# Page numbers of the cached values read into registers ahead of GpSimd's wait

## What was changed

`load_values` read one page number and issued one transfer, sixteen times over, after its wait. Now `page_numbers` reads the sixteen numbers of a pair into sixteen registers, and `load_values` issues the sixteen transfers from them. For pairs 1, 2 and 3 the reads stand ahead of the wait on `sample_pv`; for pair 0, which has no wait, they stand right ahead of the transfers. The reads for pair 2 stand behind the stores of the convolution's state.

```diff
-            def load_values(l, p):
-
-                for b in (2 * p, 2 * p + 1):
-                    for pg in range(PAGES):
-                        page = pl.value_load(pages[0:1, b * PAGES + pg:b * PAGES + pg + 1], min_val=0, max_val=POOL - 1)
-                        pl.dma_start(vpage[:, b % 2, pg, :], cache_v[ds(l * POOL + page, 1)].rearrange("a p n -> (a p) n")).then_inc(values_loaded[b % 2], 16)
+            def page_numbers(p):
+
+                return [pl.value_load(pages[0:1, n:n + 1], min_val=0, max_val=POOL - 1) for n in range(2 * p * PAGES, 2 * (p + 1) * PAGES)]
+
+            def load_values(l, numbers):
+
+                for n, page in enumerate(numbers):
+                    b2, pg = divmod(n, PAGES)
+                    pl.dma_start(vpage[:, b2, pg, :], cache_v[ds(l * POOL + page, 1)].rearrange("a p n -> (a p) n")).then_inc(values_loaded[b2], 16)
...
-                load_values(l, 0)
+                load_values(l, page_numbers(0))
...
+                numbers = page_numbers(1)
                 pl.wait_ge(sample_pv, 1)
-                load_values(l, 1)
+                load_values(l, numbers)
...
                 for p in (2, 3):
+                    numbers = page_numbers(p)
                     pl.wait_ge(sample_pv, p)
-                    load_values(l, p)
+                    load_values(l, numbers)
```

## The program it belongs to

```python
def trunk_layer(h, pos, ..., k_past, v_past, rel_bias, lam_init, w):
    h = h + 0.5 * swiglu(rmsnorm(h, w['norm_ffn1']), ...)
    z = rmsnorm(h, w['norm_mix']) @ w['w_in'] + w['b_in']
    ...
    # differential attention; the sample group has a cache
    k_all = jnp.concatenate([k_past, dk], axis=1)
    v_all = jnp.concatenate([v_past, dv], axis=1)
    attn = probs(q1, k1) - lam * probs(q2, k2)         # softmax over cache and new rows
    o = jnp.einsum('bhqk,bkhv->bqhv', attn, v_all)
    ...                                                # other branches, gates, second FFN

# for each of the DEPTH = 2 layers, DB = 8 sequences, PAST_LEN = 1024:
k_past = jnp.take(cache_k[l], page_table, axis=0).reshape(DB, PAST_LEN, 4, 64)
v_past = jnp.take(cache_v[l], page_table, axis=0).reshape(DB, PAST_LEN, 4, 64)
```

## Baseline

| | before |
|---|---|
| median of 3 runs | 2951.05 us (2950.43 to 2952.33) |
| the profiled execution | 2952.89 us, span 2951.0 us |
| TensorE matmul busy | 2861.3 us, 97% |
| VectorE busy | 2057.1 us, 70% |
| ScalarE busy | 1233.0 us, 42% |
| GpSimd busy | 121.3 us, 4% |
| chain that ended last | PE 87%, DVE 5%, issue 4%, ACT 2%, POOLq 1% |
| `vpage` transfers | 128 of 128.0 KB, median 3.3 us from issue to landing |

### Its profile

One profiled execution on the slowest core, in us unless ns is written; L12 is line 12 of the kernel. 1 busy time (PEld: TensorE's weight loads), 2 busy tenths in 40 slices (PEclk: granted clock), 3 DMA queues, 4 the chain that ended last, 5 costly groups with the idle time before them and its releaser, 6 DMA issues.

```text
span 2951.0 us, 60000 instructions
## 1 busy us (share of the span) xinstructions
PE 2861.3 (97%) x21640; PEld 2741.6 (93%) x21640; DVE 2057.1 (70%) x3666; ACT 1233.0 (42%) x2198; POOL 121.3 (4%) x219
## 2 busy tenths in 40 slices
PE   4999999999999999999999999999999999999998
PEld 4999999988889999999999999998878899999998
DVE  7888534467667678886488894346666576888855
ACT  5445423425325254544254452243352332545623
POOL 0000001230000000000000000012100000000000
PEclk9999999999999999999999999999999999999999
DMA  3222325562324312223212232446423243122232
GB/s 116 89 96 86 114 71 187 157 213 80 102 78 160 130 51 100 85 100 103 84 60 99 85 107 95 134 127 207 159 69 119 86 164 109 52 100 85 100 101 90
DMA packets 102132, 321.00 MB, mean 109 GB/s; under 512 B 13504, under 2 KB 30064, under 8 KB 100273
## 3 DMA queue, kind: packets, MB, share of 16 engines
q1 hardware_dynamic: 89424, 277.03, 27.5%
q0 software_dynamic: 12512, 41.43, 4.4%
HBM read 290.62 MB, written 29.12 MB: 108 GB/s over the span
## 4 chain that ended last, share of the span: by engine, by line
PE 87%; DVE 5%; issue 4%; ACT 2%; POOLq 1%; POOL 0%; DMA 0%; DVEq 0%; ACTq 0%
PE ps L1253 43%; PE ps L1282 33%; PE ps L1414 3%; PE ps L1265 2%; PE ps L1680 1%; PE ps L1476 1%; POOLq L586 1%; DVE Z L2235 1%; DVE w_lo L1803 1%; PE ps L1552 0%; POOL vpage L587 0%; PE ps L1576 0%; PE ps L1575 0%; ACT w_hi L738 0%; PE ps L1526 0%
## 5 line engine op out<-in xcount | busy, mean ns | idle before, releaser
L1803 DVE TENSOR_TENSOR w_lo<-w_raw,w_hi 128x1024 fp32r<-128x1024 f32 x240 | 292.5, 1223 | 367.7 <-ACT w_hi L698 364.7
L1282 PE MATMUL ps<-x_more,w_hi 128*128 128x296 f32 x2112 | 459.0, 298 | 2.3 <-DVE p_copy L1959 1.4
L1282 PE MATMUL ps<-x_hi,w_hi 128*128 128x296 f32 x1408 | 425.3, 302 | 27.6 <-ACT p_copy L802 14.9
L1282 PE MATMUL ps<-x_hi,w_lo 128*128 128x296 f32 x1408 | 424.3, 301 | 0.0
L1282 PE MATMUL ps<-x_lo,w_hi 128*128 128x296 f32 x1408 | 424.0, 301 | 0.0
L698 ACT ACTIVATE w_hi<-w_raw 128x1024 fp32r<-128x1024 f32 x224 | 234.8, 1053 | 400.7 <-PE ps L1253 198.8
L1841 DVE TENSOR_TENSOR w_lo<-w_raw,w_hi 128x512 fp32r<-128x512 f32 x445 | 300.7, 690 | 108.0 <-ACT w_hi L738 108.0
L1253 PE MATMUL ps<-x_hi,w_hi 128*128 128x296 f32 x1600 | 371.8, 314 | 1.8 <-ACT hT L1030 1.6
L1282 PEld LDWEIGHTS ps<-x_more,w_hi 128*128 128x128 f32 x2112 | 351.0, 188 | 3.5 <-DVE p_copy L1959 2.4
L1253 PE MATMUL ps<-x_lo,w_hi 128*128 128x296 f32 x1600 | 350.4, 300 | 0.0
L1253 PE MATMUL ps<-x_hi,w_lo 128*128 128x296 f32 x1600 | 350.0, 300 | 0.0
(11 more groups left out here) (351 smaller groups left out, 5093.1 us busy)
## 6 DMA issues: line engine op xcount, KB each, us to landing
w_raw<-wstream SPq DMA_DIRECT2D x420, 512.0 KB, 3.6
kpage<-cache_k SPq DMA_DIRECT2D x128, 128.0 KB, 3.0
vpage<-cache_v POOLq DMA_DIRECT2D x128, 128.0 KB, 3.3
gate_rows<-hT SPq DMA_DIRECT2D x48, 296.0 KB, 2.2
d_sg<-gate_rows SPq DMA_DIRECT2D x16, 888.0 KB, 4.7
h_rows<-hT SPq DMA_DIRECT2D x2, 1480.0 KB, 6.2
hT<-h_rows SPq DMA_DIRECT2D x2, 1480.0 KB, 6.5
hT<-h_in SPq DMA_DIRECT2D x4, 592.0 KB, 8.2
```

The lines of the kernel that those rows point to most:

```text
L1282: mm = pe.matmul(ps[:, bank, 0:HALF], wp[:, k, :], xp, start=new and k == 0 and n == 0, stop=k == KH - 1 and n == 2, skip_group_check=True)
L1803: v.tensor_tensor(w_lo[:, slot, :, :], w_raw[:, slot, :, :], w_hi[:, slot, :, :].bitcast(F32), ALU.subtract).then_inc(weights_low, 1)
```

## On the chip

New time over old: 0.9966, so close to no change.

| | before | after |
|---|---|---|
| median | 2952.33 us of 7 runs (2950.01 to 2957.3) | 2943.86 us of 7 runs (2941.97 to 2947.61) |
| the profiled execution | 2952.89 us, span 2951.0 us | 2947.61 us, span 2945.7 us |
| TensorE waits for values | 5.7 us, 2 times | 0.2 us, once |
| TensorE waits for keys | 0.3 us, once | 2.1 us, twice |

The ratio of the runs is 0.9966, 95% interval [0.9955, 0.9977]: faster by 0.34%, or 8.5 us by the medians.

What follows compares the result with a forecast made beforehand. TensorE, busy 97% of the span, was taken to bound the kernel; removing both waits and slow starts (7.6 us) and about 0.5 us of slow matmuls gave 2943 us, with 2940 to 2950.5 us for 8 times in 10.

Steps and rivals of the forecast that it cites:

- The main cause: Sample attention, each layer: GpSimd reaches pair 2 late, so TensorE waits 2.65 and 3.03 us for values; both waits go.
- The spacing of the transfers: GpSimd's value transfers of a pair: 0.7 us between issues without the number reading, instead of 1.21 us.
- The numbers of pair 2 on top: Behind the stores: about 8 us of reads hide little, eating the 8 us gained; first issue stays near 594.7 us.
- The landing: Pair 2's values, first layer: issues end near 606 us, about 3 us to land, there at 609 us.
- The margin of 4 us: Pair 2's values, first layer: there at 609 us, ahead of the 613 us at which TensorE asks for them.
- The keys of pair 3: First layer: issues end at 618.3 us, keys wanted 4 us earlier, near 622 us, and just make it.
- The sum: Both layers: waits of 2.65 + 3.03 us and slow starts, together 7.6 us, plus about 0.5 us of slow matmuls.
- the price of the slow clock: Behind both waits: slow starts (3.30 - 1.96) + (2.50 - 1.96) us, and about 0.5 us of slow matmuls behind the second.
- The rival: Issues held up, staying 1.2 us apart: TensorE waits up to 8 us longer per layer, 2967 us; chance of slower 0.10.

## Afterwards

### Why the prediction was right

**The main cause** is the one it named. TensorE waited 5.7 us for the values of pair 2, because GpSimd came to them late, behind pair 1's transfers and the stores of the convolution's state; with the change it waited 0.2 us, and the median fell from 2952.33 to 2943.86 us. The part of the change that pays is the one for pair 1: made alone it gave 2944.64 us, while the one for pairs 2 and 3 alone gave 2956.91 us, both against 2952.69 us for the kernel before. That the lateness is what counts was shown from two more sides. With nothing read ahead and only the stores moved behind pair 2, the wait at pair 2 was gone (2947.85 us, with new waits of 3.5 us at pair 3); with pair 2's numbers read twice the kernel took 2965.95 us, where the kernel before took 2953.52 us on the same chip.

**The spacing of the transfers** was put at 0.7 us without the reading of numbers. Measured: 10.4 us over fifteen intervals of pair 2, or 0.7 us. The Trainium skill says in Perfetto Trace Analysis, GPSIMD Engine Instruction, that spans of GpSimd's instructions are to be read from start to start and not by the reported duration. The trace agrees: the transfer's record is 537 ns long in both kernels, while its starts were 1.21 us apart before and 0.7 us after.

**The numbers of pair 2 on top** were put at 8 us, eating what pair 1 gains. Measured: 8.93 us of idle time ahead of its first transfer, where the kernel before had 0.36 us. The stores in front started only 6.2 us earlier, and took 1.0 us longer from the first to the last (9.8 against 8.8 us). So its first transfer came 3.3 us later than predicted (598.00 us), and the last went out at 608.4 us instead of 606 us. The landing, put at about 3 us, took longer too: the last transfer landed 5.4 us after its start, where the last one before took 2.8 us, and so the values were there near 613.9 us and not at 609 us. The median of the sixteen was 3.9 us in both kernels, so what held the last one up is not shown. The margin of 4 us that the prediction counted on was used up; 0.19 us of wait was left.

**The keys of pair 3** were said to just make it. That step failed: TensorE waited 1.16 us for them in the first layer, and 0.99 us for those of pair 2 in the second, where the kernel before waited 0.31 us. The sixteen key transfers of pair 3, as SyncE's issues and their landing show them, in the kernel after:

```profile
L506 SPq DMA_DIRECT2D kpage<-cache_k x16: 332/333/1757, 601.5 to 619.7; - x16
...
DMA to landing us min/median/max: 2.0/3.8/4.8
```

and with the change for pair 1 alone:

```profile
L506 SPq DMA_DIRECT2D kpage<-cache_k x16: 332/333/342, 600.6 to 617.4; - x16
...
DMA to landing us min/median/max: 1.9/2.9/3.6
```

With pair 2's values in a row beside them, one issue of a key took 1757 ns instead of 333 ns, which set the later ones back by 1.4 us, and the last key landed 4.5 us after its issue instead of 3.1 us. The median landing rose from 2.9 to 3.8 us; the DMA engines' busy share from 600 to 612 us was 0.93 against 0.77. The Trainium skill states in DMA: Bandwidth & Descriptors, Issuing engines are not separate DMA queues, that transfers issued by ScalarE, SyncE or GpSimd run on the same 16 DMA engines and interleave. The rows of these two kernels agree with it. That the crowding alone made the keys late was not isolated, and two things speak for caution. In the kernel before, the busy share was 0.90 in the same stretch, and yet the keys landed in 3.1 us (median). And the keys that were 0.99 us late in the second layer went out from 2024.1 to 2040.9 us, beside the end of pair 1's values and the stores, which stand alike in the kernel with pair 1's change alone, and there TensorE did not wait for them.

**The sum** was 2.65 + 3.03 us of waits, 1.9 us of slow products and about 0.5 us behind them, 8.1 us in all, against 8.5 us measured. It came out close partly by luck, with two errors against each other. Too small was the price of the slow clock, put at 2.4 us for both waits. From the first product of pair 1's keys to the first product behind the sample and prompt attention, the two layers took 369.2 us in the kernel before and 360.1 us with the change for pair 1 alone, which had no wait for values: 9.1 us, of which 5.7 us are the waits and 3.4 us what came on top. Left out were the keys, 1.8 us more of waiting: the whole change took 362.0 us there, 1.9 us more than pair 1's change alone. That leaves 7.2 us between these two profiles of before and after, inside the interval of the runs (6.8 to 13.3 us from the ratio); the medians do not show the 1.9 us (the whole change came out 0.8 us below pair 1's change alone, in another group of runs). The Trainium skill describes in TensorE: Matmul & The Clock Gate, HAM oscillation — how this bites in real kernels, how waits for transfers send TensorE back to its lower clock and the work behind them starts slow. The granted clock here agrees: 0.67 and 0.61 behind the two waits, 1.00 in the same stretches without them.

**The rival** in which the transfers stay 1.2 us apart, for 2967 us, did not come about: fourteen of the sixteen transfers of pair 1 had gone out within 8.8 us of the first's start. Hiccups of 2.65 us ahead of pair 1's last two transfers and 0.90 us ahead of pair 2's show that there is a brake in such a row, but a light one.

### What to carry to other kernels

A wait seen at one transfer can be cured one turn earlier: here the reading of register values was hidden behind the wait of pair 1, and what paid was that the stores and pair 2 behind it on the same in-order queue moved up. Reading ahead pays only where the queue really waits; made only for the pairs whose numbers hide behind nothing, it cost time (2956.91 us against 2952.69 us). And when TensorE waits for data, count the slow work behind the wait too: here 1.5 to 2.7 us on top of each wait of 2.65 us or more, whatever its length, and nothing on top of waits of 2.04 and 1.46 us.

### What was not expected of the hardware

- TensorE's clock in the later stretch from 855 to 885 us, busy throughout, was granted at 0.94 before and 0.83 after, with no wait there in either; this alone is about 3.3 us. The same products, from the first of line 1696 to the next tile, took 31.4 to 34.5 us in the two layers of the seven profiles, and not in the order of the kernels' times. Two single profiles of these kernels can't be compared to better than that over the whole span.
- The reading of one number into a register costs more than its 283 ns row and the 147 ns of register work behind it: sixteen in a row held up GpSimd for 8.9 us, or at most 0.56 us each. The Trainium skill gives about 600 ns as the least for such a load (DMA: Bandwidth & Descriptors, Latency and other measured facts); the spacing is a little under it, the duration of the record is not near it.
- The two stores of the convolution's per-sequence state hold up GpSimd's queue for long though their own records are 0.9 us: 5.62 us idle stand between them in the kernel after, and moved behind pair 2 they made pair 3 late by 2.04 and 1.46 us.
